# Paged keys and values of an attention step, loaded in another layout

**Trace summary.** The page is one execution under the profiler, slowest core; times in us unless marked ns, Lnnn a source line. Parts: engine busy times, 40 slices in busy tenths (PEclk is TensorE's granted clock), DMA queues, the critical chain, the costliest instruction groups (busy, mean ns, idle before and its releaser), DMA issues.

```text
span 1745.8 us, 39517 instructions
## 1 busy us (share of the span) xinstructions
PE 1502.7 (86%) x16145; PEld 964.8 (55%) x16145; DVE 481.8 (28%) x1082; ACT 365.5 (21%) x905; POOL 266.8 (15%) x356
## 2 busy tenths in 40 slices
PE   3999999986877666569998986799999999999990
PEld 3775454564665545257776446555555555555550
DVE  1104565644754325000111224211111111111115
ACT  2212225233334225000001121111111111111113
POOL 0000124611030000020000000122222222222220
PEclk8899999975999878679999985799999999999995
DMA  9664112241079999950202045299999999999944
GB/s 342 229 233 145 48 49 49 49 113 44 1 153 239 272 277 285 268 171 1 96 1 89 8 150 193 82 373 366 383 353 368 359 375 378 377 373 374 373 157 174
DMA packets 198164, 365.37 MB, mean 209 GB/s; under 512 B 13691, under 2 KB 79469, under 8 KB 197494
## 3 DMA queue, kind: packets, MB, share of 16 engines
q1 hardware_dynamic: 184774, 340.05, 59.3%
q0 software_dynamic: 13296, 24.05, 4.7%
HBM read 358.51 MB, written 22.41 MB: 218 GB/s over the span
## 4 chain that ended last, share of the span: by engine, by line
PE 74%; SPq 10%; DMA 5%; DVE 4%; issue 4%; DVEq 1%; ACT 1%; POOL 0%; ACTq 0%; POOLq 0%; PEldq 0%
PE bank L1329 20%; PE bank L1352 10%; PE bank L940 10%; PE bank L1211 7%; SPq L355 6%; PE bank L1261 4%; PE bank L937 4%; PE bank L1228 4%; SPq L351 3%; PE bank L1338 2%; PE bank L972 2%; DMA arena<-in_w_in_dram 2%; DMA arena<-in_w_ada_dram 1%; PE bank L1311 1%; PE bank L895 1%
## 5 line engine op out<-in xcount | busy, mean ns | idle before, releaser
L1329 PE MATMUL bank<-arena 128*32 128x256 f32 x6336 | 357.2, 381 | 1.3 <-DVE arena L1928 0.8
L1329 PEld LDWEIGHTS bank<-arena 128*32 128x32 f32 x6336 | 203.7, 110 | 138.6 <-issue 9.9
L1352 PE MATMUL bank<-arena 128*32 128x256 f32 x3168 | 184.6, 381 | 0.0
L940 PE MATMUL bank<-arena 128*128 128x512 f32 (+1 forms) x400 | 176.4, 595 | 0.0
L1937 DVE COPY arena<-bank 128x256 f32<-128x256 f32 x99 | 42.0, 425 | 416.3 <-PE bank L1329 416.3
L569 POOL DMA_INDIRECT y_rows<-arena,cur_s x99 | 98.2, 992 | 278.8 <-issue 156.4
L1211 PE MATMUL bank<-arena 128*128 128x288 f32 x512 | 128.5, 413 | 13.7 <-DMA arena<-in_w_in_dram 13.7
L1352 PEld LDWEIGHTS bank<-arena 128*32 128x32 f32 x3168 | 96.0, 110 | 66.1 <-issue 5.5
L1211 PEld LDWEIGHTS bank<-arena 128*128 128x128 f32 x512 | 99.1, 194 | 41.6 <-issue 13.8
L940 PEld LDWEIGHTS bank<-arena 128*128 128x128 f32 (+1 forms) x400 | 69.9, 179 | 89.1 <-issue 88.4
L830 ACT ACTIVATE arena<-bank 128x128 f32<-128x128 f32 x99 | 27.4, 277 | 350.7 <-PE bank L1338 350.7
(11 more groups left out here) (323 smaller groups left out, 1710.8 us busy)
## 6 DMA issues: line engine op xcount, KB each, us to landing
arena<-in_w_gate_dram SPq DMA_DIRECT2D x33, 2048.0 KB
arena<-in_w_up_dram SPq DMA_DIRECT2D x33, 2048.0 KB, 16.5
arena<-in_w_down_dram SPq DMA_DIRECT2D x33, 2048.0 KB, 16.7
arena<-in_cache_k_dram SPq DMA_DIRECT2D x128, 256.0 KB, 6.9
arena<-in_cache_v_dram SPq DMA_DIRECT2D x128, 256.0 KB, 6.4
arena<-in_w_ada_dram SPq DMA_DIRECT2D x12, 2048.0 KB, 11.4
arena<-in_w_in_dram SPq DMA_DIRECT2D x11, 2048.0 KB, 14.2
out_dram<-arena POOLq DMA_DIRECT2D x8, 512.0 KB, 3.4
```

Of the source, the lines that this page charges most:

```text
L940: ins = MM(ps[in_bank[u]][0:rows(v), :], hT[:, k, v * P:v * P + rows(v)], w[:, k, :], start=(k == 0), stop=(k == KD - 1))
L1329: ins = MM(ps[2 + q % 2][ROWS * m:ROWS * m + ROWS, 0:256], xgT[par][:, k, ROWS * q:ROWS * q + ROWS], w[:, k, 256 * (m % 2):256 * (m % 2) + ...
L1352: ins = MM(ps[6 + q % 2][ROWS * m:ROWS * m + ROWS, 0:256], hid[q][:, c, ROWS * half:ROWS * half + ROWS], w[:, 2 * half + c, DQ * m:DQ * m ...
```

**Starting point.**

| | before |
|---|---|
| median of three runs | 1753.64 us |
| profiled execution: its time / its span | 1747.64 / 1745.8 us |
| TensorE busy in the span | 1502.7 us (86%) |
| chain that ended last: TensorE / SyncE's queue / DMA | 74% / 10% / 5% |
| of it, L355 and L351 (issue of a page's DMA, page numbers) | 6% and 3% |
| loads of key pages: number, KB each, median to landing | 128, 256.0 KB, 6.9 us |
| loads of value pages | 128, 256.0 KB, 6.4 us |
| packets of DMA under 2 KB, of all | 79469 of 198164 |

**Computes.**

```python
# DEC_BATCH 8, DEC_SEQ 8, PAST_LEN 2048, PAGE_SIZE 128, B_HEADS 8, B_HEAD_DIM 64, MOBA_BLOCK 256, MOBA_TOPK 3, f32
# cache_k, cache_v (1, 160, B_HEADS, PAGE_SIZE, B_HEAD_DIM); page_table (8, 16) int32
blk_mean = page_mean[page_table].reshape(n, 8, 2, h, dh).mean(axis=2)      # page_mean = cache_k.mean over tokens
blk_score = einsum('nhtd,nbhd->nhtb', qf, blk_mean)
_, idx = top_k(blk_score, 3)                                               # 3 of 8 blocks for each query and head
ks, vs = the keys and values of the two pages of each chosen block
scores = [einsum('nhtd,nhtkd->nhtk', qf, ks), causal scores of the 8 new keys]
p = softmax(concatenate(scores)); out = p @ values
```

**Modification.** A key page is loaded with one plain transfer: partition 16h + i holds the eight keys 8i to 8i+7 of head h, 2 KB in one run, where before a page filled 32 partitions with four keys of each head, in runs of 1 KB. A value page keeps its 1 KB runs and its 32 partitions, but these are every fourth one (q, q+4, ...) and no longer 32 adjacent ones, and the pages go in the order 0, 1, 2, 3 instead of 0, 2, 1, 3. So that the scores still meet the values, the transposes write every second column of PSUM, the score matmuls read eight runs of 32 columns of the turned keys, the copies of the scores and the row maxima take other strides, and the maximum is made in three steps, not two. The page numbers are clamped once on VectorE, and SyncE's check of each number is left out.

```diff
--- before.py
+++ after.py
@@ -149,7 +149,7 @@
         ob = part(arena, SC + 2048, NT, 512)
 
         qz = part(arena, BQ, NSEQ, BH, 32)
-        keyT = [[part(arena, XR + 1024 + 2048 * n + 512 * hp, 512) for hp in range(4)] for n in range(2)]
+        keyT = [part(arena, XR + 1024 + 2048 * n, 4, 512) for n in range(2)]
         snew = [part(arena, SC + 7680 + 64 * i, 64) for i in range(2)]
         pnewT = part(arena, SC + 7936, 128)
         gseq = [part(arena, SC + 4352, KD, NSMP), part(arena, BQ + 720, KD, NSMP)]
@@ -285,7 +285,7 @@
         epsv = sm[:, 0:1]
         rows_out = sem("final_rows_stored")
 
-        sn_t = sem("snew_ready")
+        sn_t, clamped = S_("snew_ready", "page_numbers_clamped")
         h_a, mod_r = S_("hT_prompt_ready", "modulation_and_f_ready")
         ada_cp, ada_t = S_("mod_rows_copied", "mod_turned")
         qdup_r, gseq_r, y_r = S_("sample_queries_spread", "gates_spread", "y_taken")
@@ -295,7 +295,8 @@
         bs8 = mx[:, 32:40]
         nm1, m1_ = (blk[:, a:a + 1] for a in (54, 55))
         rs1 = blk[:, 56:57]
-        bmr = sm[:, 8:40]
+        bmr = part(arena, SC + 7936 + 128, 64)
+        bmp = sm[:, 8:24]
         gt8, eq8 = (part(arena, SC + 7808 + a, 8, 8) for a in (0, 64))
         ybuf = [part(arena, 2 * D * t, 2 * D) for t in range(NT)]
         fgain = part(arena, 2 * D * NT, D)
@@ -343,16 +344,22 @@
 
         def load_pages(eng, what):
 
+
             kind, p, c = what
             slot, cache = where[what][0], cache_k if kind == "k" else cache_v
-            dst = ring[slot].rearrange("p (n h c) -> p n h c", n=2, h=BH)
+            keys = ring[slot].rearrange("p (n q c) -> p n q c", n=2, q=4)
+            vals = ring[slot].rearrange("p (n h c) -> p n h c", n=2, h=BH)
             for n in range(2):
                 j = (2 * p + n) * 16 + 4 * c
                 _ins, pgs = nc.values_load_multi_w_load_instructions(
-                    pages[0:1, j:j + 4], engines=[mybir.EngineType.SP], min_val=0, max_val=cache.shape[1] - 1)
-                for q in (0, 2, 1, 3):
-                    src = cache[0, bass.ds(pgs[q], 1)].rearrange("o h (i r) d -> i (o h) (r d)", r=4)
-                    eng.dma_start(dst[32 * q:32 * q + 32, n], src).then_inc(fill[slot], 16)
+                    pages[0:1, j:j + 4], engines=[mybir.EngineType.SP], min_val=0, max_val=cache.shape[1] - 1,
+                    skip_runtime_bounds_check_because="the table is clamped to the pool's pages on VectorE")
+                for q in range(4):
+                    page = cache[0, bass.ds(pgs[q], 1)]
+                    if kind == "k":
+                        eng.dma_start(keys[:, n, q], page.rearrange("o h (i r) d -> (o h i) (r d)", r=8)).then_inc(fill[slot], 16)
+                    else:
+                        eng.dma_start(vals[q:P:4, n], page.rearrange("o h (i r) d -> i (o h) (r d)", r=4)).then_inc(fill[slot], 16)
 
         block = ctx.enter_context(nc.Block())
 
@@ -388,7 +395,7 @@
             sp.dma_start(pages[0:1, :], page_table.rearrange("n j -> (n j)").rearrange("(a b) -> a b", a=1)).then_inc(lvl_in, 16)
             for what, slot, f, n in loads[2:]:
                 if what == ("k", 0, 0):
-                    sp.wait_ge(lvl_in, 48)
+                    sp.wait_ge(clamped, 1)
                 if n:
                     sp.wait_ge(used[slot], n)
                 if what[0] == "ada":
@@ -727,18 +734,19 @@
                     act.wait_ge(key_mm, 7 * s_ + 4 * n + (0, 2)[hp] + 1)
                     if s_:
                         act.wait_ge(qks, s_)
-                    act.activation(keyT[n][hp], ps[hp][:, :], ACT.Copy).then_inc(keyA, 1)
+                    act.activation(keyT[n][:, hp], ps[hp][:, :], ACT.Copy).then_inc(keyA, 1)
 
             def block_of(p, b):
-                return S[p % 2][:, b // 2, :, 64 * (b % 2):64 * (b % 2) + 64]
+                return S[p % 2][:, b // 2].rearrange("p r (i b g) -> p b r i g", b=2, g=2)[:, b % 2]
 
             def take_scores(p, c):
                 act.wait_ge(qks, 4 * p + c + 1)
                 for k in range(2):
                     for a in range(2):
                         at = 8 * a + 2 * c + k
-                        act.activation(S[p % 2][:, c, a::2, 64 * k:64 * k + 64],
-                                       ps[4 + 2 * a + c % 2][:, 0:256].rearrange("p (r b x) -> p b r x", r=2, b=2)[:, k], ACT.Copy,
+                        act.activation(S[p % 2][:, c, a::2].rearrange("p r (i b g) -> p b g r i", b=2, g=2)[:, k],
+                                       ps[4 + 2 * a + c % 2][:, 0:256].rearrange("p (b g r i) -> p b g r i", r=2, b=2, g=2)[:, k],
+                                       ACT.Copy,
                                        accum_out=bs16[p % 2][:, at:at + 1])
                     act.drain().then_inc(ss_ev, 1)
 
@@ -1104,15 +1112,15 @@
                 s_ = 4 * p + c
                 slot, f, _u = where[("k", p, c)]
                 pe.wait_ge(fill[slot], f)
-                keys = ring[slot].rearrange("p (n h c) -> p n h c", n=2, h=BH)
+                keys = ring[slot].rearrange("p (n q c) -> p n q c", n=2, q=4)
                 for n in range(2):
                     for hp in (0, 2, 1, 3):
                         if s_ or n:
                             pe.wait_ge((keyA, keyD)[hp // 2], 4 * s_ + 2 * n + hp % 2 - 1)
-                        for o in range(2):
-                            for r in range(2):
-                                ins = TR(ps[hp][:, (2 * o + r) * P:(2 * o + r + 1) * P],
-                                         keys[:, n, 2 * hp + o, P * r:P * r + P], ident)
+                        for hi in range(2):
+                            for lo in range(2):
+                                ins = TR(ps[hp][:, 256 * lo + hi:256 * lo + 256:2],
+                                         keys[:, n, hp, P * (2 * hi + lo):P * (2 * hi + lo + 1)], ident)
                         if n == 0 or hp < 3:
                             ins.then_inc(key_mm, 1)
                 ins.then_inc(used[slot], 1)
@@ -1137,7 +1145,7 @@
                             for hh in range(2):
                                 h, r0, rr = 4 * hh + h4, 32 * (2 * n + hh), slice(64 * a, 64 * a + 64)
                                 ins = MM(ps[4 + 2 * a + c % 2][r0:r0 + 32, 0:256], qz[rr, 2 * p + n, h, :],
-                                         keyT[n][h // 2][rr, 256 * (h % 2):256 * (h % 2) + 256],
+                                         keyT[n][rr].rearrange("p q (r c) -> p (q r) c", r=2)[:, :, 32 * h:32 * h + 32],
                                          start=(h4 == 0), stop=(h4 == 3), skip_group_check=True)
                 ins.then_inc(qks, 1)
 
@@ -1455,8 +1463,9 @@
                 TSC(logf[:, h, :], af[:, h, :], omlb[:, h:h + 1], lb[:, h:h + 1], ALU.mult, ALU.add)
             v.drain()
             TSC(af, logf, -1.0, 1.0, ALU.mult, ALU.add).then_inc(mod_r, 1)
+            v.wait_ge(lvl_in, 48)
+            TSC(pages[0:1, :], pages[0:1, :], 0, cache_k.shape[1] - 1, ALU.max, ALU.min).then_inc(clamped, 1)
             v.wait_ge(silu_c, 3)
-            v.wait_ge(lvl_in, 48)
             for h in range(AH):
                 v.tensor_tensor_scan(bsum[:, h, :], reset, logf[:, h, :], 0.0, ALU.mult, ALU.add)
             v.drain()
@@ -1633,9 +1642,11 @@
                     v.wait_ge(ss_ev, NBLK * (p + 1))
                     RED(nm1, sn, AX, ALU.max)
                     TT(bs8, bs16[p % 2][:, 0:8], bs16[p % 2][:, 8:16], ALU.add)
-                    RED(bmr, S[p % 2].rearrange("p c r (b x) -> p (c r b) x", b=2), AX, ALU.max)
+                    RED(bmr.rearrange("p (y g) -> p y g", g=4), S[p % 2].rearrange("p c r (i g) -> p (c r) g i", g=4), AX, ALU.max)
                     v.drain()
-                    RED(bm8[:, 0:8].rearrange("p (c b) -> p c b", b=2), bmr.rearrange("p (c r b) -> p c b r", r=4, b=2), AX, ALU.max)
+                    RED(bmp.rearrange("p (c g) -> p c g", g=4), bmr.rearrange("p (c r g) -> p c g r", r=4, g=4), AX, ALU.max)
+                    v.drain()
+                    RED(bm8[:, 0:8], bmp.rearrange("p (b g) -> p b g", g=2), AX, ALU.max)
                     v.drain()
                 if step == 1:
                     bj = bs.unsqueeze(1).to_broadcast([P, 8, 8])
@@ -1691,7 +1702,7 @@
                                     v.wait_ge(key_mm, 7 * s_ + 4 * n + hp % 2 * 2 + 2)
                                 if s_:
                                     v.wait_ge(qks, s_)
-                                CP(keyT[n][hp], ps[hp][:, :]).then_inc(keyD, 1)
+                                CP(keyT[n][:, hp], ps[hp][:, :]).then_inc(keyD, 1)
                         if c == 0 and p >= 2:
                             take_folded(p - 2, ps[5])
                         if p and c < 2:
```

**After the run.** The kernel now needs 2.7% less time.

The kernel after took 1710.2 us (median of four executions, 1707.76 to 1712.27) against 1758.14 us for the kernel before on the same chip (1743.86 to 1769.74). The ratio is 0.9728, 95% interval 0.9686 to 0.9771. The profiled execution took 1712.27 us, with a span of 1710.4 us, 35.4 us less than before: the medians are 48 us apart, but the profiled execution of the kernel before was one of its quicker ones (1747.64 us). A ratio compares, of each kernel, the executions within 1.5% of its fastest.

What follows compares the result with a forecast made beforehand. The prediction took the DMA engines to bind the page stage; about 10 to 11 us saved in each of v0 to v2 and 5 in v3 made 36 us, so 1753.6 - 36 = 1717 us, range 1698 to 1739.

Steps and rivals of the forecast that it cites:

- The DMA engines bind the stage, not TensorE: Page-loading stage, 502 to 731 us: DMA engines saturated throughout, yet moving only 237 to 268 GB/s against 355 for plain weights.
- Keys land in under 6.6 us a chunk, and stop delaying what is behind them: Key loads: a 2 MB chunk takes 5.9 us at the plain-weight rate, under TensorE's 6.6, so nothing queued behind is delayed.
- Values gain from the spread, taken as 7.5 us a chunk: Value loads, still 1 KB runs: a chunk estimated at 7.5 us, midway between 9.0 and 5.9.
- SyncE's shorter register work only keeps it from becoming the new limit: SyncE's queue in the page stage: shorter register work only prevents a new limit; no saving of its own was given.
- The terms by phase: Value phases about 13 us rather than 23: 10 to 11 us saved in each of v0 to v2, about 5 in v3.
- The other mis-sized term: Weights queued behind the last values: they keep their 27 us and shift as a whole.
- The longer maximum costs under 1 us a phase: Longer row maximum and strided copies: they lie beside TensorE and cost under 1 us a phase.
- The way to end slower: Key chunks: strided PSUM writes or eight-run reads halve TensorE's rate, 90 us more, about 1795 us; slower by over 1%: 0.04.

**Why the prediction was right.**

**The main cause.** Before, the stage that loads the 256 pages of keys and values was limited by the DMA engines, and they were slow because each page went to 32 adjacent partitions in runs of 1 KB: 68 ns for a packet, 237 to 268 GB/s where engines were saturated. The new layouts bring that to 50 ns for a value packet and 92 ns for one of 2 KB, and up to 344 GB/s. But that pays only because the page numbers are no longer checked on SyncE. Both together took the kernel to 0.9728 of its time (1758.1 to 1710.2 us). With the new layouts and the check put back it took 1760.0 us, 1.0036 of the kernel before. With the check left out and the old layouts it took 0.9918, and there the median issue of a value page was held up to 834 ns. Each half alone is worth nothing or 0.8%, the two 2.7%. Two limits lay close together: a value chunk every 9.0 us by the DMA engines in the kernel before, and every 9.2 us by SyncE's queue with the new layouts and the check. Each hid what the other cost.

**"The DMA engines bind the stage, not TensorE": right.** The share of the DMA engines was 1.08 to 1.13 in stretches from 504 to 731 us and is 0.85 to 1.00 from 502 to 688 us now. A key chunk costs TensorE 6.6 to 6.7 us in both kernels, and no chunk of the first two value phases waits any more.

**"Keys land in under 6.6 us a chunk, and stop delaying what is behind them": right.** The queue issues the pages of a key phase in 19.7 us, 4.9 us a chunk, and a chunk's 1024 packets of 92 ns on 16 engines make 5.9 us, the figure of the forecast. TensorE still waits 4 us for the first keys of a phase, as before. With the keys changed and the value pages on adjacent partitions the kernel took 1728.5 us (0.9814); with the keys left in the old form and the values spread, 1735.6 us (0.9841). Neither is the whole; both parts are needed.

**"Values gain from the spread, taken as 7.5 us a chunk": right, for another reason.** The value issue of the last two phases takes 56.9 us for eight chunks, 7.1 us each. The estimate of 7.5 us was midway between the 9.0 us measured before and the 5.9 us at the rate of plain weights, both rates of the DMA engines. The engines could do better than 7.1 us: a chunk is 2048 packets, 128 for each of 16 engines, which at 50 ns makes 6.4 us. What sets 7.1 us is SyncE's queue: eight issues of 0.79 us from start to start and two readings of four numbers. The Trainium skill's page "SBUF — State Buffer", section "Door 1: The DMA port swizzle (why [64,N] ≈ [32,N])", says that a transfer's rate depends on how many of SBUF's 16 ports its partitions reach; by its map 32 adjacent partitions reach eight ports, and every fourth partition all 16. The trace agrees in direction: 68 to 77 ns for a packet against 50 ns at the same size, with only the target partitions and the order of the pages changed. Which port served which packet no run here shows.

**"SyncE's shorter register work only keeps it from becoming the new limit": right, and much the heaviest sentence.** It carried no number in the sum. Putting the check back cost 50 us (1710.2 to 1760.0), 1.06 us for each group of four numbers; 56 of the 64 groups lie in the stage.

**The terms by phase: the sum came near, the terms did not, and that is in part luck.** Forecast was a value phase of 13 us instead of 23, 10 to 11 us saved in each of the first three and 5 us in the last, 36 us in all, with the weights behind them moving as a whole. The medians are 48 us apart, the spans of the two profiled executions 35.4 us; the rest is in the scatter of the kernel before. In these two executions, in us:

```
                     v0            v1           v2           v3            weights   span
value phase     24.3 -> 7.7   22.1 -> 8.4  23.0 -> 8.7  31.2 -> 15.9      -         -
gain so far        17.7          26.9         39.4         45.4          37.9      35.4
```

A value phase takes about 8 us and not 13. Part of that is TensorE's own time: the forecast took its 3.6 us for a chunk, which is the time at half the full clock after a wait, and 1.9 us are enough without one. But what comes between the value phases grew, by 4.6 us before v1, 1.8 us before v2 and 9.3 us before v3, of which TensorE waits 7.95 us for the softmax of the last pair. So the phases saved 17.7, 9.2, 12.5 and 6.0 us. The wait before v3 costs nothing at the end of the stage as it stands, since the last two chunks of v3 still wait for their values, 1.50 and 4.82 us.

The other mis-sized term is the weights. They do not move with TensorE but with SyncE's queue: it has issued the last value page at 726.9 us before and at 688.1 us after, 38.8 us earlier, and the first weights are used 31.1 and 32.0 us behind that. Of the 45.4 us at the end of the values 37.9 us are left there. What is left to gain in the stage is therefore the queue's 7.1 us a chunk.

**"The longer maximum costs under 1 us a phase": wrong, by a little.** The reduction over S reads with a stride of four elements now and makes 64 maxima instead of 32, and is longer by 1.7 us; VectorE makes it between two copies of keys for which TensorE waits. In the kernel before, then after, with the wait behind it in the phases k2 and k3:

```profile
L1636 DVE TENSOR_REDUCE sm<-arena x4: 2278/2279/2280, 530.6 to 683.5; 128x32 f32<-128x2048 f32 x4
```

```profile
L1645 DVE TENSOR_REDUCE arena<-arena x4: 3964/3967/4098, 529.5 to 658.4; 128x64 f32<-128x2048 f32 x4
...
584.10 1.53 PE L1122 MATMUL bank<-cst,arena 128*128 128x128 f32 x12 [1.82 <-DVE arena L1705]
...
633.24 1.53 PE L1122 MATMUL bank<-cst,arena 128*128 128x128 f32 x12 [1.82 <-DVE arena L1705]
```

Three such waits (1.2, 1.8 and 1.8 us, in k1, k2 and k3) are 4.8 us of TensorE's time. With the value pages and the two-step maximum of before, and the keys changed, the reduction took 2.28 us and these waits were gone. What of them reaches the end was not tried by itself.

**The way to end slower did not come.** Transposes that write every second column of PSUM, and score matmuls that read eight runs, were feared at half speed, 90 us in all. A key chunk's 32 transposes take 3.71 us in both kernels, and its 64 score matmuls over eight runs 1.96 us in both. The same section of the page "SBUF — State Buffer" of the Trainium skill says that any non-contiguous access pattern in PSUM slows matmuls significantly; for these float32 transposes the trace shows no slowing (273 ns median for one, before and after), and the measurement decides.

**What to carry to other kernels.**

When the DMA engines are saturated at a low rate, look at which partitions each single transfer reaches before making its runs longer: here the spread alone took a 1 KB packet from 68 ns or more to 50 ns. Then add up what the issuing queue does for one transfer, its register work too, because it is the next limit: here 1.06 us of checks for each four pages would have eaten all that the layout brought. A clamp made once outside the queue belongs in the same change; fewer and larger transfers would cut the same cost, but were not tried here.

**What the runs showed of the hardware that was not expected.**

- The issue of a 256 KB page costs SyncE's queue 316 ns with 32 adjacent partitions, 328 ns with 128 partitions, and 602 ns with every fourth partition, though the last has as many partitions and runs as the first. With keys and values both spread, the kernel took 1725.6 us, 0.9792 of the kernel before.
- VectorE's maximum over 2048 float32 elements of a partition takes 2.28 us when they are contiguous and give 32 maxima, and 3.97 us with a stride of four elements and 64 maxima. No run separates the stride from the number of maxima.
- Taking the check of the page numbers out of SyncE's queue is worth 0.8% (0.3 to 1.3) with the old layouts and 50 us, or 3%, with the new ones.
- The layout also took away scatter: four executions of the kernel after lie within 4.5 us (1707.8 to 1712.3), those of the kernel before on the same chip within 26 us. With the check back, where the queue sets the pace in every phase, ten executions lie within 9 us, and the kernel before beside them within 34 us. A slow execution with the old layouts (1768 us) had packets of 77 ns where a quick one (1748 us) had 68 ns. What makes the adjacent transfers vary was not tried.
